# A hybrid decoder layer with 32 experts: startup, routing, expert output pieces and stores are reordered

## The chip, the cores and the metric

The program runs on one core of a Trainium2 chip. The metric is the device time of one execution in microseconds (us). A measurement of this kernel can tell about 0.2% from no change.

## What is computed

The reference is one decoder layer on 256 tokens of width 1024, all in float32. Cut to what matters:

```python
for l in range(DEPTH):
    h = rmsnorm(x, attn_norm_g[l], NORM_EPS)
    proj = h @ w_in[l]
    u, q_swa, k_swa, v_swa, q_mem, gate_logits = jnp.split(proj, offs, axis=-1)
    y_ssm = s5_branch(u, ...)
    y_swa = swa_branch(...)
    mem_h = rmsnorm(mem, mem_norm_g[l], NORM_EPS)
    ...
    y_mem = mem_branch(...)
    gates = jax.nn.sigmoid((gate_logits + b_gate[l]).astype(jnp.float32))
    merged = (gates[:, :, 0] * (y_ssm @ w_br_ssm[l])
              + gates[:, :, 1] * (y_swa @ w_br_swa[l])
              + gates[:, :, 2] * (y_mem @ w_br_mem[l]))
    x = x + merged @ w_out[l]
    x = x + moe_ffn(rmsnorm(x, ffn_norm_g[l], NORM_EPS), ...)
```

`moe_ffn` takes the 4 best of 32 experts for each token. An expert is `act @ w2[e] + b2[e]`, where `act` comes from `hid = t @ w1[e] + b1[e]` (1024 by 2048) by a clamped, gated product of its even and odd columns; `w2[e]` is 1024 by 1024. The weights of all 32 experts are 402.7 MB of float32, and every byte has to come from HBM once.

## The kernel before

The program is one hand-written stream for each engine, tied together by semaphores. Nothing reorders it: an engine runs its instructions as they stand in its block of the code. PSUM is used as eight banks; the list `JOBS` (with `ROUTING`) says which product goes to which bank, and a job waits until its bank's last user has emptied it (`begin`, `end`, `wait_emptied`).

**Startup.** SP loads x in two tiles of 128 tokens, then the block of w_in for `u` in four parts. ScalarE's queue loads the small parameters: three gain vectors into `gprm` (24 rows), the state-space parameters, gate biases and two more gains into `prm` (74 rows). TensorE runs 8 transposes of the identity that only keep it busy (`keep_clock`), transposes `gprm` (job `gparam`), runs 6 more such fillers, transposes the 16 blocks of x (jobs `xT00` to `xT11`), then `prm` (job `param`), and begins `first_products` (L970). VectorE and ScalarE multiply the gains in while they empty the banks to `hT`.

**The mixers** follow, to about 312 us. The change doesn't touch them. TensorE is busy nearly all that time, and the weight blocks of a ring of four come well ahead.

**Routing.** After the output projection (L1184), TensorE transposes the residual for the router, computes logits of the second token tile (`logits(1, ...)`, L1199), gathers (`first_gather`, L1217), counts places (`second_places`), and runs two groups of 6 fillers. VectorE picks the experts (`choose`), which needs the finished logits, and then builds the one-hot columns that the last gather before the experts needs.

**The experts.** Each expert has four units of `w_mlp1` and two of `w_mlp2`. A unit is 2 MB: 128 partitions by 16 KB. There are places for ten units (`units`), filled in turn. SP loads unit u into the place of unit u-10 once TensorE has used that one (`used`, or `y_full` for an expert's last unit). TensorE takes the units in order: `first_matrix` (L1303) waits for each unit in `arrived`, then adds the bias (L1315); VectorE and ScalarE form `act_sb` (64 tokens in 2 halves of 64 partitions by 512 columns); `act_transposes` (L1323) turns it with four 128 by 128 transposes; `second_matrix` (L1338) multiplies by `w_mlp2`; `scatter` (L1354) adds the result into four PSUM banks `acc`. All 192 units go through once, since no expert has more than 64 tokens here. In the view of `w_mlp1` a partition's 16 KB is one piece of HBM (`(j p i) n`, two rows of 8 KB). In that of `w_mlp2` it is two pieces of 8 KB (`q=2`, `i=2` rows of 4 KB each).

**The end.** After the last scatter TensorE reads the largest count, goes round a loop of three passes whose body is skipped (L1438 to L1440), drains, and sets `acc_full`. VectorE waits for that, adds the residual for four pieces of 128 by 512 (L1916), and SP stores each (L507). VectorE and SP have been through their own copies of that loop before.

## Time and profile before

| | |
|---|---|
| median of three runs | 1280.94 us (1280.16 to 1281.85) |
| the profiled execution | 1281.63 us |
| its span | 1279.9 us, so 1.7 us lie around it |
| TensorE busy (matmuls) | 1221.8 us, 95% |
| VectorE, ScalarE, GpSimd busy | 22%, 16%, 7% |
| granted TensorE clock | 0.997 of full speed |
| moved by DMA | 452.90 MB in 71208 packets, mean 354 GB/s |

A profile is read here for what ends the last wait of a stage. That TensorE is busy for 95% of the span does not yet say that it is the bound: matmuls overlap, and a stage can have TensorE nearly full and still be paced by loads.

### The profile page before, as it was taken

The numbers are of one execution on the slowest core, as the hardware profiler recorded it, in microseconds if no ns is written. First come the engines' busy times: TensorE is split into PE (matmuls) and PEld (weight loads), VectorE is DVE, ScalarE is ACT, GpSimd is POOL, SyncE is SP. The second block draws the span as 40 slices with busy tenths as digits, with TensorE's granted clock in tenths as the row PEclk, the third lists the DMA queues.
The fourth block names the chain that finished last, engine by engine and source line by source line (L and its number), as shares of the span: only waits on it lengthen the run. The fifth ranks groups of instructions, "written<-read, shape, count | busy, mean of one in ns | idle before, by whom it ended". The sixth has DMA issues, their size and how long they took to land.

```text
span 1279.9 us, 14739 instructions
## 1 busy us (share of the span) xinstructions
PE 1221.8 (95%) x6153; PEld 561.0 (44%) x6153; DVE 280.8 (22%) x692; ACT 206.9 (16%) x420; POOL 92.2 (7%) x189
## 2 busy tenths in 40 slices
PE   8999999999999999999999999898999989898986
PEld 4447888887533333333333333333332323233321
DVE  4876126313211021010210101020110101010101
ACT  2215447500211001011010101000010101010100
POOL 1294800000200000000000000000000000000000
PEclk9999999999999999999999999999999999999999
DMA  9732428176889999999999999999999999999994
GB/s 309 253 132 81 155 43 311 68 278 215 328 351 405 415 428 426 426 425 426 426 425 425 424 425 425 425 426 426 427 426 426 426 426 425 425 424 425 426 424 173
DMA packets 71208, 452.90 MB, mean 354 GB/s; under 512 B 15286, under 2 KB 17416, under 8 KB 38376
## 3 DMA queue, kind: packets, MB, share of 16 engines
q1 hardware_dynamic: 70960, 451.92, 86.5%
q8 instruction: 51, 0.84, 0.3%
q14 instruction: 13, 0.11, 0.0%
q10 hardware_dynamic: 184, 0.04, 0.0%
HBM read 448.66 MB, written 1.05 MB: 351 GB/s over the span
## 4 chain that ended last, share of the span: by engine, by line
PE 60%; DMA 33%; SPq 2%; DVE 1%; ACT 1%; issue 1%; POOL 1%; PEldq 0%; ACTq 0%; DVEq 0%; PEld 0%; POOLq 0%
DMA arena<-in_w_mlp 33%; PE ps L1303 22%; PE ps L1101 10%; PE ps L1338 7%; PE ps L942 6%; PE ps L1277 3%; PE ps L1354 3%; PE ps L1184 2%; SPq L410 2%; PE ps L970 1%; PE ps L1315 1%; PE ps L1323 1%; PE ps L927 1%; PE ps L1382 1%; PE ps L1088 0%
## 5 line engine op out<-in xcount | busy, mean ns | idle before, releaser
L1303 PE MATMUL ps<-arena 128*64 128x512 f32 x2048 | 471.3, 600 | 25.1 <-DMA arena<-in_w_mlp 23.7
L1303 PEld LDWEIGHTS ps<-arena 128*64 128x64 f32 x2048 | 137.9, 137 | 305.6 <-issue 267.3
L1338 PE MATMUL ps<-arena 128*64 128x512 f32 x1024 | 232.5, 598 | 14.5 <-DMA arena<-in_w_mlp 14.5
L1861 DVE TENSOR_SCALAR arena<-ps 128x512 f32<-128x512 f32 x32 | 22.1, 692 | 764.7 <-PE ps L1315 764.7
L1101 PE MATMUL ps<-arena 128*128 128x256 f32 x704 | 155.4, 380 | 0.6 <-ACT arena L738 0.5
L1101 PEld LDWEIGHTS ps<-arena 128*128 128x128 f32 x704 | 132.6, 190 | 21.2 <-issue 3.7
L1338 PEld LDWEIGHTS ps<-arena 128*64 128x64 f32 x1024 | 70.2, 136 | 163.0 <-issue 141.5
L942 PE MATMUL ps<-arena 128*128 128x512 f32 x192 | 82.9, 592 | 0.0
L1277 PEld LDWEIGHTS ps<-arena 128*128 128x128 f32 x480 | 55.8, 191 | 24.3 <-issue 24.3
L1354 PE MATMUL ps<-sq,arena 64*128 64x512 f32 x256 | 63.6, 615 | 0.7 <-ACT sq L849 0.7
L1277 PE MATMUL ps<-arena 128*128 128x128 f32 x480 | 61.6, 281 | 0.0
L841 ACT COPY arena<-ps 128x512 f32<-128x512 f32 x32 | 18.8, 586 | 231.7 <-PE ps L1323 231.7
L942 PEld LDWEIGHTS ps<-arena 128*128 128x128 f32 x192 | 36.3, 190 | 45.0 <-issue 45.0
L849 ACT COPY sq<-ps 128x512 f32<-128x512 f32 x32 | 18.8, 586 | 169.1 <-PE ps L1338 169.1
L845 ACT ACTIVATE arena<-arena 128x512 f32<-128x512 f32 x32 | 20.2, 631 | 150.3 <-DVE arena L1861 150.3
L1354 PEld LDWEIGHTS ps<-sq,arena 64*128 64x128 f32 x256 | 22.0, 186 | 41.8 <-issue 40.2
L859 ACT COPY arena<-ps 128x512 f32<-128x512 f32 x16 | 9.4, 586 | 172.3 <-PE ps L1382 172.3
L836 ACT COPY arena<-ps 128x512 f32<-128x512 f32 x32 | 18.8, 586 | 110.7 <-PE ps L1277 105.2
L1315 PE MATMUL ps<-arena 32*64 32x512 f32 x256 | 34.8, 613 | 0.0
L1184 PE MATMUL ps<-arena 128*128 128x512 f32 x64 | 28.1, 593 | 0.0
L638 ACT COPY arena<-ps 128x512 f32<-128x512 f32 (+2 forms) x44 | 21.8, 557 | 23.3 <-PE ps L927 10.2
L1323 PEld LDWEIGHTS ps<-ident,arena 128*128 128x128 f32 x128 | 13.4, 140 | 26.0 <-issue 26.0
(222 smaller groups left out, 692.6 us busy)
## 6 DMA issues: line engine op xcount, KB each, us to landing
arena<-in_w_mlp SPq DMA_DIRECT2D x192, 2048.0 KB, 40.3
arena<-in_w_in SPq DMA_DIRECT2D x10, 2048.0 KB, 8.5
arena<-in_w_mem_kv SPq DMA_DIRECT2D x2, 2048.0 KB, 9.6
arena<-in_w_br_swa SPq DMA_DIRECT2D x2, 2048.0 KB, 12.3
arena<-in_w_out SPq DMA_DIRECT2D x2, 2048.0 KB, 8.6
arena<-in_w_in SPq DMA_DIRECT2D x4, 512.0 KB, 7.2
arena<-in_w_br_ssm SPq DMA_DIRECT2D x1, 2048.0 KB, 7.6
arena<-in_w_br_mem SPq DMA_DIRECT2D x1, 2048.0 KB, 8.3
```

Source lines behind the costliest of these rows:

```text
L410: sp.dma_start(toep[GCH * t:GCH * t + GCH, j, :, :, GCH * t:P], lag[32 * j:32 * j + GCH, :, :, 0:w]).then_inc(toep_in, 16)
L638: nc.scalar.copy(dst, src).then_inc(bank_free[BANK[name]], 1)
L942: ins = mm(o, lhs[:, k, P * t:P * t + P], w[:, k, :], start=(k == 0), stop=(k == KD - 1))
L1101: ins = mm(o[:, SEQ * c:SEQ * c + SEQ], w[:, k, P * ch:P * ch + P], rhs[:, k, :], start=(k == 0), stop=(k == kn - 1), skip_group_check=True)
L1184: ins = mm(o, merged[:, k, P * t:P * t + P], w[:, k, :], start=(k == 0), stop=(k == KD - 1))
L1277: ins = mm(ps[:, b, P * k:P * k + P], h2[:, t, P * (4 * n + k):P * (4 * n + k) + P], onehot[:, t, :], start=(t == 0), stop=(t == TT - 1), ...
L1303: ins = mm(ps[SLOTS * h:SLOTS * h + SLOTS, H0 + n, :], hgT[:, k, SLOTS * par:SLOTS * par + SLOTS], w[:, 512 * q:512 * q + 512], start=(k = ...
L1315: ins = mm(ps[SLOTS * h:SLOTS * h + SLOTS, H0 + n, :], bias_row[rows, par, :], b1_sb[rows, :], start=False, stop=True, skip_group_check=True)
L1323: ins = nc.tensor.transpose(ps[:, TB, P * (2 * n + j):P * (2 * n + j) + P], act_sb[:, par, n, P * j:P * j + P], ident[:, :])
L1338: ins = mm(ps[SLOTS * o:SLOTS * o + SLOTS, b, :], src[:, 2 * (q // 2) + i, SLOTS * (q % 2):SLOTS * (q % 2) + SLOTS], w[:, 512 * o:512 * o ...
L1354: mm(acc[t][h], scT[SLOTS * h:SLOTS * h + SLOTS, par, P * t:P * t + P], y_sb[SLOTS * h:SLOTS * h + SLOTS, :], start=False, stop=False, ski ...
L1861: V.tensor_scalar(hid_g, h[:, :, :, 0], LIMIT, None, ALU.min).then_inc(glu_in, 1)
```

## The change

It has five parts. (1) TensorE's start: 16 fillers first, then x's first tile, then `gparam`, then x's second tile; only the 8 rows of one gain are needed for that. The other two gains travel with `prm` (now 90 rows), which is transposed behind the fourth of the first products. ScalarE runs a small copy before it has anything to do, so that its function table is loaded then. VectorE's copy of the log steps moves behind its first two multiplies. (2) Routing: the two residual transposes go ahead of all of the second tile's logits, the second half of the gather goes behind them, and one group of 6 fillers is dropped. (3) `w_mlp2` is read in 16 KB pieces, as `w_mlp1` is. (4) So that the rows fit, `act_transposes` becomes 16 products of 64 by 64 with the identity for each expert. (5) Each of the last scatter's four products signals by itself; VectorE adds into a place of its own, `out_sb`, and SP stores, ahead of the loop of passes on each engine.

```diff
-            w2v = w_mlp2.rearrange("e (u q p i) n -> e u p q (i n)", p=P, q=2, i=2)
+            w2v = w_mlp2.rearrange("e (u p i) n -> e u p (i n)", p=P, i=4)
...
+            def store_outputs(p):
+
+                for t in range(TT):
+                    for n in range(2):
+                        sp.wait_ge(out_ready, p * (2 * TT) + (2 * t + n + 1))
+                        sp.dma_start(out[P * t:P * t + P, 512 * n:512 * n + 512],
+                                     out_sb[:, t, 512 * n:512 * n + 512]).then_inc(out_done, 16)
+
+            store_outputs(0)
...
+                    store_outputs(p)
+                    sp.wait_ge(out_done, (p + 1) * (16 * 2 * TT))
+                    sp.sem_inc(again_stored, 1)
...
-            act.dma_start(gprm[0:8, :], attn_norm_g.rearrange("(k p) -> k p", p=P)).then_inc(gprm_in, 16)
-            act.dma_start(gprm[8:16, :], mem_norm_g.rearrange("(k p) -> k p", p=P)).then_inc(gprm_in, 16)
-            act.dma_start(gprm[16:24, :], ffn_norm_g.rearrange("(k p) -> k p", p=P)).then_inc(gprm_in, 16)
+            act.dma_start(gprm[:, :], attn_norm_g.rearrange("(k p) -> k p", p=P)).then_inc(gprm_in, 16)
...
+            act.dma_start(prm[74:82, :], mem_norm_g.rearrange("(k p) -> k p", p=P)).then_inc(prm_in, 16)
+            act.dma_start(prm[82:90, :], ffn_norm_g.rearrange("(k p) -> k p", p=P)).then_inc(prm_in, 16)
+            act.wait_ge(pool_step, 1)
+            nc.scalar.copy(gT_all[:, 8:24], half[:, :])
...
+            nc.scalar.copy(gT_all[:, 8:24], bank("param")[:, 74:90])
...
-            keep_clock(bank("xT00"), 8)
-            pe.wait_ge(gprm_in, 3 * 16)
-            transposes("gparam", [gprm[:, :]])
-            keep_clock(bank("xT00"), 6)
+            keep_clock(bank("xT00"), 16)
             for t in range(TT):
                 pe.wait_ge(x_in[t], 16)
                 for h in range(2):
                     transposes(f"xT{t}{h}", [xres[:, t, P * k:P * k + P] for k in range(4 * h, 4 * h + 4)])
-            pe.wait_ge(prm_in, 5 * 16)
-            pe.wait_ge(ldt_ready, 1)
-            transposes("param", [prm[:, :]])
+                if t == 0:
+                    pe.wait_ge(gprm_in, 16)
+                    transposes("gparam", [gprm[:, :]])
...
+                    if k == 1:
+                        pe.wait_ge(prm_in, 7 * 16)
+                        pe.wait_ge(ldt_ready, 1)
+                        transposes("param", [prm[:, :]])
...
-            logits(1, range(4), ("hT10",))
             residual_transposes("hT11", 1, (4, 5))
             residual_transposes("hT12", 1, (6, 7))
+            logits(1, range(4), ("hT10",))
+            logits(1, range(4, KD), ("hT11", "hT12"))
             first_gather(0, 1, YB)
-            logits(1, range(4, KD), ("hT11", "hT12"))
-            keep_clock(bank("hT10"), 6)
             second_places()
...
+                if not isinstance(eg, int):
+                    nc.tensor.transpose(ps[:, TB, 0:P], ident[:, :], ident[:, :])
                 for n in range(2):
-                    for j in range(2):
-                        ins = nc.tensor.transpose(ps[:, TB, P * (2 * n + j):P * (2 * n + j) + P],
-                                                  act_sb[:, par, n, P * j:P * j + P], ident[:, :])
+                    for j in range(4):
+                        for h in range(2):
+                            s, col = slice(SLOTS * h, SLOTS * h + SLOTS), SLOTS * (4 * n + j)
+                            ins = mm(ps[s, TB, col:col + SLOTS], act_sb[s, par, n, SLOTS * j:SLOTS * j + SLOTS],
+                                     ident[s, s], start=(n == 0 and j == 0), stop=(n == 1 and j == 3),
+                                     skip_group_check=True)
                 ins.then_inc(actT_full, 1)
...
-                                 src[:, 2 * (q // 2) + i, SLOTS * (q % 2):SLOTS * (q % 2) + SLOTS],
+                                 src[:, r, :],
...
-                        mm(acc[t][h], scT[SLOTS * h:SLOTS * h + SLOTS, par, P * t:P * t + P],
+                        ins = mm(acc[t][h], scT[SLOTS * h:SLOTS * h + SLOTS, par, P * t:P * t + P],
                            y_sb[SLOTS * h:SLOTS * h + SLOTS, :], start=False, stop=False,
                            skip_group_check=True)
+                        if final:
+                            ins.then_inc(acc_full, 1)
...
-            pe.drain().then_inc(acc_full, 1)
...
-            dve.wait_ge(ldt_in, 16)
-            V.tensor_copy(prm[32:48, :].rearrange("q (h s) -> q h s", h=2),
-                          ldt_raw[32:48, :].unsqueeze(2).broadcast_to([PAIRS, 2, STATE])).then_inc(ldt_ready, 1)
             wait_full(dve, "gparam")
-            link(V.tensor_copy(gT_all[:, :], bank("gparam")[:, 0:24]), bank_free[BANK["gparam"]], TURN["gparam"])
+            link(V.tensor_copy(gT_all[:, 0:8], bank("gparam")[:, 0:8]), bank_free[BANK["gparam"]], TURN["gparam"])
             for t in range(TT):
...
-                V.tensor_tensor(act_sb[:, par].rearrange("p n (i c) -> p n i c", i=2),
-                                hid_l.rearrange("p n (c i) -> p n i c", i=2),
-                                hid_s.rearrange("p n (c i) -> p n i c", i=2), ALU.mult).then_inc(act_ready, 1)
+                V.tensor_tensor(act_sb[:, par].rearrange("p n (i c) -> p n i c", i=4),
+                                hid_l.rearrange("p n (c i) -> p n i c", i=4),
+                                hid_s.rearrange("p n (c i) -> p n i c", i=4), ALU.mult).then_inc(act_ready, 1)
...
+            def outputs(p, first_pass):
+
+                if not first_pass:
+                    dve.wait_ge(out_done, p * (16 * 2 * TT))
+                for t in range(TT):
+                    for n in range(2):
+                        c = slice(512 * n, 512 * n + 512)
+                        dve.wait_ge(acc_full, p * (2 * TT) + (2 * t + n + 1))
+                        V.tensor_tensor(out_sb[:, t, c], acc[t][n], xres[:, t, c], ALU.add).then_inc(out_ready, 1)
+
             moe(0, True)
+            outputs(0, True)```

Three places show how the streams stand. On TensorE, at the start of the program, before:

```order
L920 MATMUL ps<-ident 128x128 [waits consts]
L920 MATMUL ps<-ident 128x128 x7
L927 MATMUL ps<-ident,arena 128x24 [waits gprm_in]
L920 MATMUL ps<-ident 128x128 x6
L927 MATMUL ps<-ident,xres 128x128 [waits x_in0]
L927 MATMUL ps<-ident,xres 128x128 x7
L927 MATMUL ps<-ident,xres 128x128 [waits x_in1]
L927 MATMUL ps<-ident,xres 128x128 x7
L927 MATMUL ps<-ident,prm 128x74 [waits ldt_ready,prm_in]
L970 MATMUL ps<-arena 128x512 [waits bank_free1,u_part_in0]
L970 MATMUL ps<-arena 128x512 [waits bank_free3]
```

The same place now:

```order
L929 MATMUL ps<-ident 128x128 [waits consts]
L929 MATMUL ps<-ident 128x128 x15
L936 MATMUL ps<-ident,xres 128x128 [waits x_in0]
L936 MATMUL ps<-ident,xres 128x128 x7
L936 MATMUL ps<-ident,arena 128x8 [waits gprm_in]
L936 MATMUL ps<-ident,xres 128x128 [waits x_in1]
L936 MATMUL ps<-ident,xres 128x128 x7
L976 MATMUL ps<-arena 128x512 [waits bank_free1,u_part_in0]
L976 MATMUL ps<-arena 128x512 [waits bank_free3]
L976 MATMUL ps<-arena 128x512 x2
L936 MATMUL ps<-ident,prm 128x90 [waits ldt_ready,prm_in]
```

`gparam` moved from ahead of x to between x's tiles, and `param` moved behind the fourth of the first products. The waits for the bank that VectorE empties (`bank_free1`, `bank_free3`) now stand right behind the transposes.

On TensorE, in the routing of the second token tile, before (L1217 gathers, L1199 computes logits, L927 transposes the residual, L1227 and L1228 count places, L920 fills):

```order
L1217 MATMUL ps<-arena 128x128 [waits h2_ready,onehot0_ready,bank_free7,bank_free6]
L1217 MATMUL ps<-arena 128x128 x3
L1199 MATMUL ps<-arena 128x32 [waits bank_free5,bank_free3]
L1199 MATMUL ps<-arena 128x32 x3
L927 MATMUL ps<-ident,xres 128x128 [waits bank_free4,bank_free0]
...
L1217 MATMUL ps<-arena 128x128 x4
L1199 MATMUL ps<-arena 128x32 [waits bank_free2,bank_free4]
L1199 MATMUL ps<-arena 128x32 x3
L920 MATMUL ps<-ident 128x128 x6
L1227 MATMUL ps<-chosen,before_bf 128x32 [waits chosen_ready]
```

The same place now (the same lines are L1227, L1209, L936, L1237 and L929):

```order
L1227 MATMUL ps<-arena 128x128 [waits h2_ready,onehot0_ready,bank_free7,bank_free6]
L1227 MATMUL ps<-arena 128x128 x3
L936 MATMUL ps<-ident,xres 128x128 [waits bank_free4,bank_free0]
...
L1209 MATMUL ps<-arena 128x32 [waits bank_free5,bank_free3]
L1209 MATMUL ps<-arena 128x32 x3
L1209 MATMUL ps<-arena 128x32 [waits bank_free2,bank_free4]
L1209 MATMUL ps<-arena 128x32 x3
L1227 MATMUL ps<-arena 128x128 x4
L1237 MATMUL ps<-chosen,before_bf 128x32 [waits chosen_ready]
```

The logits now end four gather products earlier, and those four stand where the fillers did.

On SP, at the end of the program, now (before, the four stores were the last rows ahead of the closing branch, behind the loop):

```order
L440 DMA arena<-in_w_mlp 128x4096 [waits used] x4
L480 DMA layer_out<-arena 128x512 [waits out_ready] x4
L485 TENSOR_LOAD count [waits count_ready]
L485 ISA x2
L486 UNCONDITIONAL_BRANCH
```

The stores moved ahead of the load of the count and of the loop's branches, which so come behind them.

## Rows read from the trace of the kernel before

**Rows 1.** Windows of the experts' stage; columns: window, length, engines' busy us, TensorE clock, DMA share, GB/s

```profile
352.00:356.00 4.00, 4.00 (x20) 1.37 (x21) 2.77 (x12) 0.81 (x2) 0.00 (x0) 1.00 0.01 2
356.00:400.00 44.00, 41.98 (x209) 15.94 (x206) 7.63 (x19) 5.73 (x9) 0.00 (x0) 1.00 0.99 411
400.00:404.00 4.00, 4.00 (x13) 1.07 (x13) 0.00 (x0) 0.00 (x0) 0.00 (x0) 0.65 1.04 442
404.00:408.00 4.00, 4.00 (x20) 1.20 (x18) 0.00 (x0) 0.00 (x0) 0.00 (x0) 0.92 0.84 322
...
420.00:720.00 300.00, 300.00 (x1488) 109.42 (x1486) 41.84 (x97) 30.42 (x51) 0.00 (x0) 1.00 1.01 425
720.00:1250.00 530.00, 493.40 (x2398) 175.87 (x2396) 67.08 (x159) 47.69 (x80) 0.00 (x0) 1.00 1.01 425
```

**Rows 2.** Waits over the whole span: us in total, times, longest

```profile
PE ps L1303 <- DMA arena<-in_w_mlp: 23.7, 21, 1.8
...
PE ps L1338 <- DMA arena<-in_w_mlp: 14.5, 18, 1.2
```

**Rows 3.** Windows: 2 KB pieces; then a slow, a fast and a slow stretch

```profile
44.00:48.00 4.00, 4.00 (x11) 1.77 (x10) 3.97 (x2) 0.69 (x1) 0.00 (x0) 1.00 1.05 386
1029.00:1039.00 10.00, 10.00 (x50) 3.23 (x52) 0.00 (x0) 0.59 (x1) 0.00 (x0) 1.00 0.99 415
1039.00:1057.00 18.00, 13.90 (x66) 4.38 (x60) 2.67 (x4) 1.22 (x2) 0.00 (x0) 1.00 1.01 431
...
1115.00:1125.00 10.00, 10.00 (x54) 4.40 (x52) 0.00 (x0) 0.89 (x2) 0.00 (x0) 1.00 0.99 418
```

**Rows 4.** Timeline of TensorE's start: start us, us, instructions [idle <-releaser]

```profile
1.74 1.97 PE L920 MATMUL ps<-ident 128*128 128x128 f32 x8 [1.74 <-POOL ident L529]
6.02 0.30 PE L927 MATMUL ps<-ident,arena 24*128 24x24 f32 x1 [2.31 <-DMA arena<-in_ffn_norm_g]
...
7.58 3.62 PE L927 MATMUL ps<-ident,xres 128*128 128x128 f32 x16
...
11.12 14.44 PE L970 MATMUL ps<-arena 128*128 128x512 f32 x32
```

**Rows 5.** The source view of x's loads (L374)

```profile
DMA to landing us min/median/max: 3.7/4.1/4.5
```

**Rows 6.** Chain that ended last, in the routing: start us, us, what

```profile
344.50 0.81 PE ps L1199 x8
...
345.79 0.89 PE ps L1217 x8
...
350.20 2.02 PE ps L1217 x16
```

**Rows 7.** Groups of TensorE by form: shapes xcount, busy us, mean ns; idle before

```profile
L1026 PE MATMUL ps<-arena 128*64 128x32 f32 x128 | 4.3, 224 | 0.1
...
L1199 PE MATMUL ps<-arena 128*128 128x32 f32 x32 | 3.8, 268 | 0.0
...
L1077 PE MATMUL ps<-arena 64*32 64x128 f32 x128 | 2.0, 271 | 0.0
```

**Rows 8.** Chain again, at one expert's transposes of `act_sb`

```profile
383.64 0.59 PE ps L1323 x4
```

**Rows 9.** Timeline of the end: last scatter, VectorE's adds, SP's stores

```profile
1267.88 1.99 PE L1354 MATMUL ps<-sq,arena 64*128 64x512 f32 x8 [0.69 <-ACT sq L849]
...
1274.66 2.48 DVE L1916 TENSOR_TENSOR xres<-ps,xres 128x512 f32<-128x512 f32 x4 [23.31 <-PEq L1443]
1275.38 2.13 SPq L507 DMA_DIRECT2D layer_out<-xres  x4
```

**Rows 10.** Source views of the loop of passes: durations ns, first and last start us

```profile
L477 SPq TENSOR_LOAD <-count x1: 498/498/498, 1231.5 to 1231.5; - x1
...
L478 SPq ALU_OP  x3: 33/33/50, 1233.0 to 1234.4; - x3
...
L1440 PEldq COMPARE_BRANCH  x3: 221/232/3800, 1269.0 to 1274.1; - x3
```

37 lines of the change are left out of this document (16 added, 21 removed).

## The prediction, made before the changed kernel had run

> **What bounds the kernel now.** I read the windows of the stages first, then the waits, then the two ends of the program. From 420 us on, the DMA engines are full (share 1.01) and move 425 GB/s; TensorE is without a gap until 720 us and then has 493.4 busy us in 530 [rows 1]. So it first works off the ten units that were loaded ahead and then runs at the pace of the loads: 38.2 us of waits for `in_w_mlp` [rows 2]. The reader should see that from 420 us to the end of the loads nothing but bytes and their rate counts. That stretch holds two thirds of the program, and TensorE's 95% there is no bound. Before it, TensorE sets the pace: at 352 to 356 us the DMA engines do nothing (2 GB/s), since all ten places are full until the first unit is used, and at 404 to 408 us they fall to 322 GB/s once more [rows 1]. So a microsecond taken from TensorE before about 407 us starts the paced stretch a microsecond earlier, and one taken from it inside is worth nothing. Behind the last load, about 12 us are again a chain of single steps.
>
> **Startup.** Before, TensorE has 8 fillers from 1.74 us, waits until 6.02 us for the third gain, runs 6 fillers, and begins the 16 transposes of x at 7.58 us; the first product starts at 11.12 us [rows 4]. A transpose takes 3.62/16 = 0.23 us [rows 4]. Now 16 fillers last from 1.74 to 1.74 + 16 x 0.23 = 5.4 us. x's tiles are the first loads that SP issues and land 3.7 and 4.5 us after that [rows 5], so the first is there. Then 16 transposes and `gparam` (3.6 + 0.2) end at 9.2 us. The first product needs VectorE's copy and multiply, which begin when `gparam` is done at 7.4 us, so they are covered by the second tile's transposes. That is 11.1 - 9.2 = 1.9 us earlier. `param`, which was ahead of the first product in both sums, now comes 2 us into the products for 0.2 us: **1.7 us** gained. ScalarE's table load only has to be over before the fifth step of the products; nothing interrupted those 32 records before (14.44 us, 0.45 each [rows 4]), so its move is worth nothing on the path. Two more small loads now stand in `prm_in`, but ScalarE's queue issues nine loads as before, and TensorE asks for them no earlier than it did. Everything to 312 us hangs on TensorE or on work that starts from its results, so the 1.7 us pass through.
>
> **Routing.** On the chain stand four gather products of 0.89 us between the halves of the logits [rows 6]. Now the transposes fill the wait for the residual, both halves of the logits follow, and those gather products move behind, where TensorE waited for VectorE's choice with fillers. The choice then starts 0.9 us earlier, and so does the gather at 350.20. The transposes now come without the 0.81 us of logits ahead of them [rows 6], but the wait that these covered is that for the last residual add, and it ends as the first gather does. **0.9 us.** Dropping six fillers costs nothing, as the gather products take their place.
>
> **The 64 by 64 products.** Four transposes took 0.59 us [rows 8]. Sixteen products are 32 records. The nearest row by load and stream is L1026 (128 by 64, 32 columns), 4.3/128 = 34 ns a record; L1077, whose small tiles run beside each other, takes 2.0/128 = 16 ns [rows 7]. So 32 records take 0.5 us at best and 1.1 us by the nearest row. I take 1.1, so +0.5 us for each expert. Only the block before 407 us counts, that of the first expert: **-0.5 us**. The others are covered by TensorE's slack; how far that cover goes is the first rival.
>
> TensorE: Matmul & The Clock Gate of the Trainium skill (Part 1, on the gap between matmuls) says that with hardware decoding off the sequencer spends about 62 ns on each MATMUL. By that 32 records would take 2.0 us, 1.4 more than before, and the time would come to about 1281 us by the count of rival (a). L1077 has 16 ns in this trace, so the measurement decides and the sum doesn't use it.
>
> **16 KB pieces.** From 720 to 1240 us the rate has one low in every 29.6 us, which is one expert: ten microseconds at 416 GB/s, and 431 between. There are sixteen such lows; one and its neighbour, and one three experts on, stand in [rows 3]. Two units of `w_mlp2` are 4.19 MB, which is ten microseconds; so the lows are `w_mlp2`, the only units in 8 KB pieces. At 416 they take 10.08 us, at 431 9.73 us: 0.35 us an expert. Experts 2 to 31 are loaded in the full stretch, so 30 x 0.35 = **10.5 us**. That is the upper end. It is also what I take, since after the change a unit of `w_mlp2` is the same transfer as one of `w_mlp1`: 2 MB in one block, 128 pieces of 16 KB. The lower end is zero, if the lows have a cause other than the piece. Between them lies a fixed cost for each piece: 2 KB pieces ran at 386 GB/s [rows 3], which is 84.9 ns a piece on each of 16 engines, an 8 KB piece takes 315.1, and the line through both saves 8.1 ns for each 16 KB, 3.9 us in all (8 pieces, 60 units).
>
> DMA: Bandwidth & Descriptors of the Trainium skill (Specifications) states that transfers of 512 B or more are enough for line rate. By that rule 8 KB and 16 KB are alike, and this term would be zero, which is the third rival; the trace has 386, 416 and 431 GB/s for 2, 8 and 16 KB pieces, so it speaks against the rule here.
>
> **The end.** The last scatter starts at 1267.88 us, but VectorE's adds only at 1274.66, behind TensorE's loop of passes, whose first branch alone takes 3.8 us [rows 9, 10]. Now the first add can start at about 1268.7 us, behind the first product. Four adds take 2.48 us [rows 9], so they end at 1271.2. Before, the span ended 2.8 us behind the last add (1277.1 to 1279.9), of which I count 0.4 for the close, an estimate; by the stores alone it would now end at 1274.0. But SP has its loop behind the stores, the last of which is issued by about 1271.8 (0.53 us each [rows 9]). Before, that took from 1231.5 to 1234.5 us, 3.0 us, out of sight [rows 10]. So SP is through at 1271.8 + 3.0 = 1274.8 us; TensorE at 1274.6, as before; VectorE, with a loop like SP's, at about 1274. With 0.4 us to close, the end is at 1275.2 instead of 1279.9 us: **4.7 us**. At best, with all loops out of the way, it would be 5.9 us; at worst, with a branch of 3.8 us on SP too, 1.0 us.
>
> **Sum.** 1.7 + 0.9 - 0.5 + 10.5 + 4.7 = 17.3 us from the profiled execution's 1281.6 us gives 1264.3 us. That execution is 0.7 us above the median of the runs, so I predict **1264.0 us**.
>
> **Rivals.** (a) TensorE becomes the bound. Of its 38.2 us of waits the faster loads take 10.5, which leaves 27.7, or 0.87 us for each expert; the block of 16 products may last 0.59 + 0.87 = 1.46 us, 46 ns a record. If neither the weight loads hide nor the two 64 by 64 tiles run beside each other, a record takes about 108 ns: half of L1199's 3.8/32 = 119 ns for 128 columns to load [rows 7], and as much to stream. Then the block is 3.5 us, and the program gains 32 x 2.9 = 93 us of TensorE's work, of which 38 go into waits: 1281 + 55 - 2.6 - 4.7 = 1329 us. It is slower than before from 63 ns on. With the loads in line but the streams beside each other, 59 ns, it would be 32 x 0.44 = 14 us over the forecast, 1278 us, the edge of no change. Against both stand the nearest rows, 16 and 34 ns. Chance 0.05 for the first and 0.03 for the second. (b) SP's or VectorE's first branch stalls like TensorE's did, as it must jump over the code of the body: the end gains 1.0 us, 1267.7 us. For it: TensorE's 3.8 us. Against: SP's own loop of 3.0 us had a body too. Chance 0.15. (c) The lows are not the piece's: 1274.5 us. Chance 0.1. (d) The piece has only its fixed cost: 1270.6 us. Chance 0.1. (e) The change at the start or in the routing doesn't do what it says, as the bank waits take the place of the gain: 1266.6 us, inside the range.
>
> **How the numbers follow.** The forecast, 1261 to 1267 with (e) in it, has 0.57; (b) 0.15; (d) 0.1; (c) 0.1; (a) 0.05 and 0.03.  The range begins at the best end, 1.2 us under the forecast, and goes a further 1.7 us down: the clock granted from 400 to 408 us is 0.65 and 0.92 [rows 1], which is 3.4 us at the lower level of 1.2 GHz, and that need not come again. It ends just above (d): 1260.5 to 1271.5 us. It leaves (a) and (c) out. About 0.2%, 2.6 us, can be told from no change. Faster 0.92, same 0.03, slower 0.05.
>
> **What would show it.** The first product's block starts near 9.2 us, and the first product of the experts 2.6 us earlier. The ten-microsecond lows are gone and the full stretch is at 430 GB/s; packets fall by about 8200. The 32 records of the new products take about 1.1 us, and TensorE still waits for `in_w_mlp`. The first add starts within 1 us of the last scatter's start, and SP's loop stands behind the stores. The prediction fails if those waits go to zero (a), if the rate stays at 425 (c), or if the span ends over 5 us behind the last store's issue (b).

## The result, and the profile after

The changed kernel runs in 1272.51 us (median of 4 runs, 1271.33 to 1275.0) beside 1280.7 us (4 runs, 1280.16 to 1281.85) of the kernel before: a ratio of 0.9935, 95% interval 0.9921 to 0.9949. It is faster, as forecast, but by 8.2 us instead of 16.9, and it lies 1.0 us above the range. The profiled execution took 1271.33 us with a span of 1269.6, so 10.3 us less than the one of before; the sum below is made between these two.

Its windows over the paced stretch (columns as in [rows 1]):

```profile
408.00:412.00 4.00, 4.00 (x48) 1.86 (x46) 0.00 (x0) 0.59 (x1) 0.00 (x0) 1.00 0.99 348
420.00:720.00 300.00, 300.00 (x1768) 114.24 (x1768) 42.26 (x91) 29.18 (x49) 0.00 (x0) 1.00 1.01 428
720.00:1200.00 480.00, 460.87 (x2674) 173.16 (x2668) 71.18 (x154) 44.73 (x75) 0.00 (x0) 1.00 1.01 427
```

From 420 us on the rate went from 425 to 427 GB/s, where the forecast had 430 [rows 1]. That is most of the miss; the rest is taken apart below. The packets fell by 8185, as forecast. TensorE is still not the bound; its waits for the experts' weights fell from 38.2 [rows 2] to 22.4 us (the forecast had 27.7):

```profile
PE ps L1312 <- DMA arena<-in_w_mlp: 17.5, 15, 1.3
PE ps L1351 <- DMA arena<-in_w_mlp: 4.9, 8, 1.2
```

TensorE's start in the timeline, to be held against [rows 4]:

```profile
1.75 3.41 PE L929 MATMUL ps<-ident 128*128 128x128 f32 x16 [1.75 <-POOL ident L535]
5.00 1.04 PE L936 MATMUL ps<-ident,xres 128*128 128x128 f32 x8
5.97 0.22 PE L936 MATMUL ps<-ident,arena 8*128 8x8 f32 x1
6.12 1.09 PE L936 MATMUL ps<-ident,xres 128*128 128x128 f32 x8
7.97 3.70 PE L976 MATMUL ps<-arena 128*128 128x512 f32 x8 [0.76 <-DMA arena<-in_w_in]
11.51 0.24 PE L936 MATMUL ps<-ident,prm 90*128 90x90 f32 x1
```

The first product starts 3.15 us earlier than the 11.12 us of [rows 4], not 1.9: each of x's transposes takes 0.13 us, where it took 0.23. What the product waits for now is the first part of `w_in`.

The chain in the routing, beside [rows 6]:

```profile
340.15 0.89 PE ps L1227 x8
341.04 0.55 PE ps L936 x4
341.59 1.72 PE ps L1209 x16
...
346.13 2.02 PE ps L1227 x16
```

The last gather starts at 346.13 us instead of 350.20, 4.07 us earlier; the start and the routing together gave that.

The end in the timeline, beside [rows 9]:

```profile
1260.92 1.99 PE L1367 MATMUL ps<-sq,arena 64*128 64x512 f32 x8 [0.69 <-ACT sq L858]
...
1262.08 2.48 DVE L1928 TENSOR_TENSOR arena<-ps,xres 128x512 f32<-128x512 f32 x4 [16.60 <-PE ps L1367]
1262.80 2.55 SPq L480 DMA_DIRECT2D layer_out<-arena  x4
```

The adds start 1.16 us behind the scatter (6.8 before), but from the scatter's start to the end of the span it is 8.7 us, where it was 12.0: 3.3 us are gained, not 4.7. So the 10.3 us are 4.1 to the experts' start, 3.3 at the end and 2.9 between, which is what the pieces gave less the longer products.

### The profile page after: what moved, and what is told of

The parts are those of the page before. It is cut to its first block, busy times and chain, and to the rows that moved or that the text cites. A ratio compares the mean times of both kernels' runs of the same rounds, so it can differ in the third digit from the quotient of the medians.

```text
span 1269.6 us, 16524 instructions
## 1 busy us (share of the span) xinstructions
PE 1232.1 (97%) x7045; PEld 577.4 (45%) x7045; DVE 293.7 (23%) x692; ACT 207.3 (16%) x422; POOL 92.5 (7%) x189
## 3 DMA queue, kind: packets, MB, share of 16 engines
HBM read 448.66 MB, written 1.05 MB: 354 GB/s over the span
## 4 chain that ended last, share of the span: by engine, by line
PE 70%; DMA 24%; SPq 2%; DVE 1%; ACT 1%; POOL 1%; issue 1%; DVEq 0%; ACTq 0%; POOLq 0%
PE ps L1312 26%; DMA arena<-in_w_mlp 23%; PE ps L1351 10%; PE ps L1111 10%; PE ps L951 6%; PE ps L1286 4%; PE ps L1367 4%; PE ps L1194 2%; PE ps L1336 2%; SPq L412 2%; PE ps L1324 1%; PE ps L976 1%; PE ps L1397 1%; PE ps L936 1%; DMA arena<-in_w_in 0%
## 5 line engine op out<-in xcount | busy, mean ns | idle before, releaser
L1312 PE MATMUL ps<-arena 128*64 128x512 f32 x2048 | 469.6, 599 | 19.0 <-DMA arena<-in_w_mlp 17.5
L1312 PEld LDWEIGHTS ps<-arena 128*64 128x64 f32 x2048 | 138.7, 137 | 293.5 <-issue 267.7
L1351 PE MATMUL ps<-arena 128*64 128x512 f32 x1024 | 232.1, 598 | 5.0 <-DMA arena<-in_w_mlp 4.9
L1351 PEld LDWEIGHTS ps<-arena 128*64 128x64 f32 x1024 | 69.0, 136 | 153.6 <-issue 139.9
L951 PE MATMUL ps<-arena 128*128 128x512 f32 x192 | 82.9, 592 | 0.0
L1367 PE MATMUL ps<-sq,arena 64*128 64x512 f32 x256 | 63.6, 615 | 0.7 <-ACT sq L858 0.7
L858 ACT COPY sq<-ps 128x512 f32<-128x512 f32 x32 | 18.8, 586 | 159.3 <-PE ps L1351 159.3
L1336 PEld LDWEIGHTS ps<-ident,arena 64*64 64x64 f32 x1024 | 32.3, 134 | 26.0 <-issue 26.0
L1367 PEld LDWEIGHTS ps<-sq,arena 64*128 64x128 f32 x256 | 22.0, 186 | 41.8 <-issue 40.2
L1336 PE MATMUL ps<-ident,arena 64*64 64x64 f32 x1024 | 36.7, 221 | 0.0
L1881 DVE TENSOR_TENSOR arena<-arena 128x512 f32<-128x512 f32 x32 | 35.0, 1094 | 1.1
```

The costliest lines, as they stand in the source:

```text
L951: ins = mm(o, lhs[:, k, P * t:P * t + P], w[:, k, :], start=(k == 0), stop=(k == KD - 1))
L1312: ins = mm(ps[SLOTS * h:SLOTS * h + SLOTS, H0 + n, :], hgT[:, k, SLOTS * par:SLOTS * par + SLOTS], w[:, 512 * q:512 * q + 512], start=(k = ...
L1336: ins = mm(ps[s, TB, col:col + SLOTS], act_sb[s, par, n, SLOTS * j:SLOTS * j + SLOTS], ident[s, s], start=(n == 0 and j == 0), stop=(n == ...
L1351: ins = mm(ps[SLOTS * o:SLOTS * o + SLOTS, b, :], src[:, r, :], w[:, 512 * o:512 * o + 512], start=(r == 0), stop=(r == KD - 1), skip_grou ...
L1367: ins = mm(acc[t][h], scT[SLOTS * h:SLOTS * h + SLOTS, par, P * t:P * t + P], y_sb[SLOTS * h:SLOTS * h + SLOTS, :], start=False, stop=Fals ...
L1881: V.tensor_tensor(act_sb[:, par].rearrange("p n (i c) -> p n i c", i=4), hid_l.rearrange("p n (c i) -> p n i c", i=4), hid_s.rearrange("p ...
```

## The experiments

Each ran beside the kernel before on the same chip; the two compare as ratios, and differences in us are between medians.

**Pieces and products apart.** `f_t4_8k` is the changed kernel with the pieces and the products of before; `f_t4_16k` has only the products undone, `f_p16_8k` only the pieces (these two do the same work but give another result); `after_again` is the changed kernel.

```diff
-            w2v = w_mlp2.rearrange("e (u p i) n -> e u p (i n)", p=P, i=4)
+            w2v = w_mlp2.rearrange("e (u q p i) n -> e u p q (i n)", p=P, q=2, i=2)
...
-                    for j in range(4):
-                        for h in range(2):
...
+                    for j in range(2):
+                        ins = nc.tensor.transpose(ps[:, TB, P * (2 * n + j):P * (2 * n + j) + P],
```

> The changed kernel with parts 3 and 4 undone: w_mlp2 again in 8 KB pieces, act_sb turned by four 128 by 128 transposes, its columns ordered as before. What is left are the start, the routing and the end. Theory A (a piece has a fixed cost of about 8 ns on a DMA engine, so the pieces are worth 3.8 us, and the 64 by 64 products cost under 1 us on the path): 1273.2 to 1275, that is 1280.7 less 4.1 at the front and 3.3 at the end, and 2 to 3 us above the changed kernel. Theory B (the pieces are worth the 10.5 us of the forecast and TensorE's new products or VectorE's slower multiply give 6 back): the same time for this one, but the next kernel tells. The rate from 480 to 1200 us should be 425.5 GB/s with lows of 416.

> The changed kernel with part 4 alone undone: w_mlp2 in 16 KB pieces, but four 128 by 128 transposes and the old column order. The rows of w_mlp2 then meet other columns of act, so this kernel computes another result than the reference in the experts' second product; all work and all bytes are the same. Theory A: 3.5 to 4 us below the kernel with 8 KB pieces, and 0.5 to 1 us below the changed kernel, about 1271. Theory B: about 10 us below the kernel with 8 KB pieces, 1264.

> The changed kernel with part 3 alone undone: 8 KB pieces with the sixteen 64 by 64 products, again with another result in the experts' second product. Theory A: 0.5 to 1 us above the kernel with transposes and 8 KB pieces, 1274.5 to 1276. Theory B: 5 to 6 us above it.

> The changed kernel unchanged, on the chip and in the rounds of the other three: 1272.5, within 1.5 us. Its runs spread over 3.7 us where before's spread over 1.7; if the spread comes from TensorE's clock, its slower profile shows more time at the lower level.

Beside 1281.74 us: 1275.25 (ratio 0.9944, 0.993 to 0.9958), 1271.67 (0.992, 0.9907 to 0.9934), 1274.13 (0.9941, 0.9927 to 0.9955) and 1273.22 us (0.9932, 0.9918 to 0.9945). The larger pieces are worth 3.6 us with the old transposes and 0.9 with the new products. In neither pair are they worth ten. The theory that the pieces gave ten microseconds and the products ate six falls. The small 0.9 has a reason of its own: four of the five runs of `f_p16_8k` have a mean clock of 0.998 or 0.999 and the five of `after_again` 0.996 or 0.997, which by the last section is worth up to 3.4 us. The profiled executions of the two (clock 0.996 and 0.997) are 3.9 us apart, 1277.07 against 1273.22, like the other pair.

**Which rate belongs to which piece.** The forecast read the ten slow microseconds in each 29.6 as the 8 KB pieces' own rate, 416, and the 431 between as that of 16 KB. If so, a kernel all in 8 KB runs at 416. `r_w1_8k` has `w_mlp1` in 8 KB, `r_all_8k` both matrices, and `r_all_4k` was to have both in 4 KB (all three with the same work, but another result). From `r_w1_8k`:

```diff
-            w1v = w_mlp1.rearrange("e (j p i) n -> e j p (i n)", p=P, i=2)
+            w1v = w_mlp1.rearrange("e (j q p) n -> e j p q n", p=P, q=2)
```

> The changed kernel with the units of w_mlp1 in 8 KB pieces and those of w_mlp2 in 16 KB ones (the rows of a unit then stand in another order than the products take them, so the values of the output differ, not the work). Fixed cost per piece (about 8 ns, as the forecast's rival (d) had it and as the first four runs bear out): 20 of an expert's 30 us now consist of the small pieces, so 16 more pieces an expert and engine, 30 experts: 16 x 30 x 8 ns = 3.8 us for each unit pair, times 2 as w_mlp1 has four units = 7.7 us, about 1281 us, stretch at 424 to 425 GB/s. The forecast's reading (8 KB runs at 416, 16 KB at 431): 20 us at 416 and 10 at 431 in place of 431 throughout: 20 x 30 x 0.036 = 21 us, about 1294 us.

> The changed kernel with every unit of the experts' weights in 8 KB pieces (rows in another order, so other output values, the same work). Fixed cost of 8 ns a piece: 24 more pieces an expert and engine in 30 experts, 5.8 us for w_mlp1's 16 and w_mlp2's 8 being 7.7 + 3.8 = 11.5 us in all, about 1284.5 us, the stretch at 422 GB/s without lows. The forecast's reading (8 KB = 416 GB/s): the whole stretch at 416, 385 MB in 925 us instead of 901: about 1297 us. If the size of a piece doesn't matter at all and only the mix of two sizes did: 1273 us.

> The changed kernel with every unit of the experts' weights in 4 KB pieces (rows in another order, so other output values, the same work). A unit has 32 pieces an engine instead of 8, six units an expert and 30 experts: 4320 more pieces on each engine, at 8 ns 34.6 us, about 1308 us, the stretch near 411 GB/s. If the cost of a piece shrinks with its size, so that the time of the stretch goes by bytes down to some size: under 1290 us.

Measured beside 1282.05 us: 1279.36 (0.9983, 0.9973 to 0.9992), 1284.14 (1.0017, 1.0008 to 1.0027) and 1292.43 us (1.0083, 1.0068 to 1.0098). A window of `r_all_8k`, like its neighbour of 240 us:

```profile
720.00:960.00 240.00, 227.56 (x1326) 86.19 (x1324) 37.46 (x84) 22.48 (x38) 0.00 (x0) 1.00 1.01 421
```

All 8 KB is 421 GB/s, not 416, and all 16 KB is 427, not 431. `r_all_8k` has 48 more pieces an expert and engine than the changed kernel, 1440 in all (its expectation counts 24, but the 11.5 us it gets are those of 48), and is 10.9 to 11.6 us slower than its two medians: 7.6 to 8.1 ns a piece. `r_all_4k` came out 16 us under its expectation, and its count of packets from 720 to 1200 us says why:

```profile
DMA packets 34011, 200.20 MB, mean 417 GB/s; under 512 B 1524, under 2 KB 1524, under 8 KB 17663
```

Only about 16,000 of the 32,000 large packets are under 8 KB. The two halves of a row of `w_mlp1` lie side by side at both ends and were moved as one, so only `w_mlp2` was in 4 KB pieces. Against `r_all_8k` that is 16 more pieces in a unit and engine, 960 in the 60 units, for 8.3 us: 8.6 ns a piece. `r_w1_8k`, with 960 more than the changed kernel, gives 6.4 to 7.1. So a cost of some 8 ns for each piece fits from 4 to 16 KB within what the medians can tell. The forecast's line through the 2 KB stretch had 8.1 ns, and that it comes so near is in part luck: it used 416 for 8 KB, and with 421 it gives 9.4 ns.

What the lows were shows in the kernel before when its packets are counted: here from 1092.5 to 1097.5 and, in the second fence, from 1097.5 to 1102.5 us.

```profile
DMA packets 266, 2.10 MB, mean 419 GB/s; under 512 B 16, under 2 KB 16, under 8 KB 16
```

```profile
DMA packets 215, 2.15 MB, mean 429 GB/s; under 512 B 16, under 2 KB 16, under 8 KB 16
```

The first window holds 7.9 KB a packet, so `w_mlp2` almost alone, at 419; the second holds 10 KB a packet, so the engines are passing back to `w_mlp1`, at 429. The window from 1087.5 to 1090 us, with both sizes (103 packets, 1.03 MB), is already at 413. The low begins as the first engines enter the small pieces, and the high as they leave them. `r_w1_8k` has the same low of ten microseconds, about 417, with the sizes exchanged, and again at the entry to the small pieces. So neither end of that swing is the lasting rate of a piece. That rate can be read in this kernel too, from windows that hold one size of weight packet only. From 1094 to 1097 us it is 8 KB, from 1104.5 to 1115.5 us 16 KB:

```profile
DMA packets 155, 1.26 MB, mean 421 GB/s; under 512 B 1, under 2 KB 1, under 8 KB 1
```

```profile
DMA packets 320, 4.72 MB, mean 429 GB/s; under 512 B 32, under 2 KB 32, under 8 KB 32
```

The swing itself comes from how a window counts: it takes a packet's bytes whole, at the packet's start. When the packets under way on the 16 engines shrink from 16 to 8 KB, fewer bytes start than move, and when they grow again, more. Worked out from the packets of the trace, in 1 us slices of the kernel before from 720 to 1200 us, the view's way gives 416 GB/s on the way into the small pieces and 435 on the way out. With each packet's bytes spread over its own duration, the same slices have 424.6 and 424.3, with 421.0 where only 8 KB packets move and 427.7 where only 16 KB ones do. The DMA engines did not slow down at the change of size, and the two lasting rates are those of `r_all_8k` and of the changed kernel.

**The start.** `s_start` is the kernel before with the start alone. `g_fill` is the kernel before with more fillers and nothing else:

```diff
-            keep_clock(bank("xT00"), 8)
+            keep_clock(bank("xT00"), 22)
```

> The kernel before with the start alone. The forecast had 1.7 us for it: 1280.3 us beside 1282.0. What the changed kernel's trace shows is 3.4 to 3.5 us by the o products: 1278.6 us, x's transposes 1.0 us for eight, first product near 8.0 us.

> The kernel before with 22 fillers instead of 8 ahead of the wait for the three gains, so that TensorE has no idle gap from 3.7 to 6.0 us; everything else stays. Theory 1 (x's transposes took 0.23 us each because TensorE had been idle ahead of them, and take 0.13 behind fillers): the fillers end at about 6 us, the 16 transposes take 2.1 us instead of 3.6, the first product starts 1.5 us earlier or as soon as its operands allow, 1280.5 us beside 1282.0. Theory 2 (they are slow for their place in time, up to some 10 us from the start, or because they are the first of their shape): 3.6 us as before, no gain, or 0.1 to 0.3 us later, 1282.1 us.

Beside 1281.66 us `s_start` took 1278.53 (0.9975, 0.9965 to 0.9984), 3.1 us less, and `g_fill` 1279.67 (0.9979, 0.997 to 0.9989), 2.0 us less. TensorE's start in `g_fill`:

```profile
1.75 4.75 PE L920 MATMUL ps<-ident 128*128 128x128 f32 x22 [1.75 <-POOL ident L529]
6.43 0.24 PE L927 MATMUL ps<-ident,arena 24*128 24x24 f32 x1
6.59 0.87 PE L920 MATMUL ps<-ident 128*128 128x128 f32 x6
7.30 1.91 PE L927 MATMUL ps<-ident,xres 128*128 128x128 f32 x16
9.41 0.28 PE L927 MATMUL ps<-ident,prm 74*128 74x74 f32 x1 [0.19 <-DMA prm<-in_mem_k_gain]
9.53 6.66 PE L970 MATMUL ps<-arena 128*128 128x512 f32 x15
```

With no gap ahead of them the 16 transposes take 1.91 us instead of 3.62, at nearly the same place in time. The source view has the single records in ns, of the kernel before and then of `g_fill`:

```profile
L927 PE MATMUL ps<-ident,xres x16: 421/421/421, 7.6 to 10.8; 128*128 128x128 f32 x16
```

```profile
L927 PE MATMUL ps<-ident,xres x16: 272/273/273, 7.3 to 8.9; 128*128 128x128 f32 x16
```

They start 0.21 us apart in the one and 0.11 in the other. So they were slow because TensorE had done only 8 fillers and then nothing for 2.31 us ahead of `gparam` [rows 4]; of the two, the gap and the small number of fillers, the runs do not single out one. The column of the granted clock reads 1.00 in both, but the traces hold no entry of the clock before 12.1 us in the kernel before, 4.8 in the changed kernel and 6.2 in `g_fill`. At just these times the records come to start twice as fast, which is the ratio of the two levels, so TensorE most likely ran at 1.2 GHz until then. In the kernel before the first product was still in the slow stretch: its second record starts 0.94 us behind its first (11.12 and 12.06 us), in the changed kernel 0.54. That is 0.4 us more than the 3.15, and the first gather of [rows 6], 3.46 us earlier now (343.61 and 340.15), agrees.

**The routing alone.** `rt_only` is the kernel before with this:

```diff
-            logits(1, range(4), ("hT10",))
             residual_transposes("hT11", 1, (4, 5))
             residual_transposes("hT12", 1, (6, 7))
+            logits(1, range(4), ("hT10",))
+            logits(1, range(4, KD), ("hT11", "hT12"))
             first_gather(0, 1, YB)
-            logits(1, range(4, KD), ("hT11", "hT12"))
-            keep_clock(bank("hT10"), 6)
```

> The kernel before with the routing's new order alone: transposes, both halves of the logits, then the second gather. Forecast: 0.9 us from the last o product to the experts' start, 1280.9 us beside 1281.8; as the changed kernel's trace reads, 0.6 us, 1281.2. If the reorder does nothing by itself: 1281.8. All of these are close to what the runs can tell apart; the row to read is the last gather, which started at 350.20 us.

1280.07 us beside 1281.54 (0.9988, 0.9978 to 0.9997). Its last gather starts at 349.28 us, 0.92 earlier than in [rows 6], but the residual add it all hangs on also came 0.31 us earlier (343.34 against 343.65). The reorder's own part is 0.6 us. The 1.5 us between the medians are more than the trace accounts for; this profiled execution lacks the stretch at the lower clock around 400 us that [rows 1] have. The timeline, from the residual add to the choice:

```profile
343.34 0.69 DVE L1774 TENSOR_TENSOR xres<-ps,xres 128x512 f32<-128x512 f32 x1 [1.05 <-PE ps L1184]
...
346.55 0.25 DVE L1780 SCALAR_TENSOR_TENSOR arena<-ps,ss,br_bc 128x32 f32<-128x32 f32 x1 [1.50 <-PE ps L1199]
...
347.94 0.19 PE L1227 MATMUL ps<-chosen,before_bf 128*128 128x32 bf16 x1 [0.52 <-DVE chosen L1786]
```

From the end of the add to VectorE's first step of the choice it is 2.5 us, where the kernel before had 3.3 (344.34 to 347.60), so 0.7 of the forecast's 0.9; and from there to the products of the choice 1.39 instead of 1.26 us, which takes 0.1 of it back.

**Cheaper transposes with the large pieces.** `best_t4` gives half h of the first product's output the columns of 512 neighbouring hidden units, so that the two banks side by side make up a unit's 128 rows, and four transposes do for 16 KB pieces too:

```diff
-                            q = 2 * n + h
+                            q = 2 * h + n
...
+                for i in range(4):
+                    ins = nc.tensor.transpose(ps[:, TB, P * i:P * i + P],
+                                              act_sb[:, par].rearrange("p n c -> p (n c)")[:, P * i:P * i + P],
+                                              ident[:, :])
```

> A correct kernel with 16 KB pieces and only four transposes of 128 by 128: half h of the first matrix's output takes the columns of hidden units 512 h to 512 h + 511 (instead of every second block of 256), and the multiply writes its result with the two banks side by side, so that one transpose gives all 128 rows of a unit of w_mlp2. TensorE's block is 0.6 us instead of 1.1. Theory A (pieces worth 3.6 us, products 0.5 us before the stream starts and nothing after): 1272.7 us. If the products cost more than their first block, as the run with part 4 undone hints (1271.67 against 1273.22): 1271.7 us. If the 1.1 us block had cost nothing: 1273.2.

1271.1 us (0.9914, 0.9901 to 0.9928), 1.4 and 2.1 us less than the changed kernel's two medians (1272.51 and 1273.22); `f_t4_16k` was 0.8 and 1.5 us less. So the small products cost more than the 0.5 us of the forecast. One block of 1.08 us instead of 0.59 stands at 379.6 us, as the forecast had it. A second, the second expert's, stands at 410 us, where the loads are still short of their rate (348 GB/s from 408 to 412 us, above); it should count for the same reason, 1.0 us in all, but no run has it alone. The block behind these, at 1247 us, which the chain that ended last goes through, costs nothing. With the short block TensorE only waits for the load behind it, and the scatter that follows starts at the same time. The changed kernel, then `best_t4`:

```profile
1254.66 1.99 PE L1367 MATMUL ps<-sq,arena 64*128 64x512 f32 x8
```

```profile
1251.07 3.65 PE L1346 MATMUL ps<-arena 128*64 128x512 f32 x16 [0.58 <-DMA arena<-in_w_mlp]
1254.65 1.99 PE L1362 MATMUL ps<-sq,arena 64*128 64x512 f32 x8
```

What the medians show beyond 1.0 us is within what they can tell.

**The end.** `e_end` is the kernel before with the end alone. `best_both` is `best_t4` with each engine's loop of passes behind one branch and the count read ahead (`np_pe` and `np_all` follow below):

```diff
+            with sp.If(most > SLOTS):
...
+                with sp.Fori(1, PASSES) as p:
```

> The kernel before with the end alone: outputs per product into a tile of their own, SP's, TensorE's and VectorE's loops of passes behind them. The forecast had 4.7 us: 1277.3 us beside 1282.0. The changed kernel's trace shows 3.35 us from the last scatter to the end: 1278.7 us. From the last scatter's start to the end 8.7 us, SP's loop as the last.

> The correct kernel with four transposes and 16 KB pieces (best_t4), and in it the loops of further passes behind one branch each (as no expert has more than 64 tokens, none of it runs), with the count read ahead: by SP before its stores, by TensorE before its last second matrix, by VectorE before its adds. If SP's loop of 3.3 us and its load of the count (0.8 us) are the end, as the changed kernel's trace reads: the end follows the last store's landing or TensorE's branch, 1.5 to 2 us earlier, 1269.4 us beside 1271.1. If TensorE's branch of 3.4 us over the skipped code decides (it ended 0.5 us before SP): 0.5 to 1 us, 1270.3 us.

`e_end` took 1278.14 us beside 1281.66 (0.9974, 0.9963 to 0.9985), 3.5 us less. `best_both` took 1270.5 (0.9911, 0.9898 to 0.9925), which can't be told from `best_t4`: my reading that SP's loop alone was the end fell. The source view of SP's stores has the reason. First the changed kernel, then `best_both`; in [rows 9]'s kernel the same view has 2.1/2.2/2.3:

```profile
DMA to landing us min/median/max: 2.7/3.0/4.3
```

```profile
DMA to landing us min/median/max: 2.4/2.7/4.0
```

The last store is issued at 1264.9 us in the changed kernel and lands 4.3 us later, at 1269.2, behind SP's loop, which is through at 1268.7. In `best_t4` it is the other way round: the last store lands by 1268.8 us, and the last branch of SP's loop comes behind it:

```profile
L486 SPq COMPARE_BRANCH  x3: 40/45/54, 1267.5 to 1268.9; - x3
```

So there are two ends within half a microsecond of each other, and `best_both` took away only one. The DMA view of the changed kernel from 1263 us to the end:

```profile
GB/s 99 0 0 37 360 348 360 348 75 12 25 236 397 360 410 323 348 434 372 360 373 459 348 286 37 25 25 25 87 12 0 12 25 25 12 0 0 0 0 0
...
q1 hardware_dynamic: 576, 1.05, 43.7%
q8 instruction: 2, 0.03, 2.0%
q14 instruction: 2, 0.02, 0.6%
```

Four instruction fetches stand among the stores, and behind the bulk there is a tail of about 1.6 us, mostly at 12 to 25 GB/s, which is what one engine of the sixteen moves at most (427/16 = 27). So I took the loops away, from TensorE alone (`np_pe`) and from all engines (`np_all`):

```diff
-            with pe.Fori(1, PASSES) as p:
-                with pe.If(most > p * SLOTS):
-                    pe.wait_ge(out_ready, 2 * TT * p)
-                    moe(p, False)
```

> The correct kernel with four transposes and 16 KB pieces (best_t4), without TensorE's loop of further passes (none of it runs here, as no expert has more than 64 tokens; with other inputs the output would lack them). The end after the last scatter's start was 8.5 us in best_t4 and 8.1 with SP's loop guarded, and the last store took 3.7 and 4.0 us to land, where the kernel before had 2.3. Theory F (instruction fetches of about 1 us each, four of them from 1262 us on, that the jump over the loops' code calls for, stand on one DMA engine in front of the output's pieces): those of TensorE are gone, the last store lands within 3 us, 1270.3 us beside best_t4's 1271.1 on the median. Theory S (the last store is slow because its data come in four separate issues while the engines are cold, or for another cause): 3.7 to 4.0 us as before, 1271.1 us.

> The same without the loops of further passes on all engines (none of them runs here). Theory F: no fetch among the stores, the last store lands in 2.3 us as in the kernel before, the end after the last scatter's start is 8.5 - 1.6 = 6.9 us, 1269.4 us. Theory S: the last store lands in 3.7 to 4.0 us, the end stays at 8.1 to 8.5 us, 1270.7 to 1271.1 us.

Beside 1281.54 us: 1270.53 (0.9914, 0.9898 to 0.9931) and 1267.88 us (0.9896, 0.988 to 0.9913). Without TensorE's loop the `q8` fetches are gone and the last store lands in 3.3 us, by 1268.2; SP's loop, through at 1268.6 us, is then the end (1269.0). Without any loop no fetch is left and the stores land as before the change:

```profile
L480 SPq DMA_DIRECT2D layer_out<-arena x4: 332/336/352, 1261.1 to 1262.9; - x4
...
DMA to landing us min/median/max: 2.1/2.2/2.3
```

From the first add to the end it is 5.2 us (1260.42 to 1265.6) where `best_t4` has 7.3, `best_both` 6.9 and `np_pe` 6.6. So the 2.1 us are the price of the loops as a whole, of SP's own time in its loop and of the fetches among the stores: SP's loop taken away alone gives 0.4, TensorE's alone 0.7. The fetches of TensorE were there in the kernel before as well, at 1269.9 and 1273.5 us, ahead of its stores.

**A version that keeps the loops.** In `best_jump` the rest of the first pass stands twice on each engine, once with the loops behind it and once without, so that the jump over their code comes ahead of the rest, at a time when all wait for loads:

```diff
+                with pe.If(most > SLOTS):
+                    rest()
+                    with pe.Fori(1, PASSES) as q:
+                        with pe.If(most > q * SLOTS):
+                            pe.wait_ge(out_ready, 2 * TT * q)
+                            moe(q, False)
+                with pe.If(most <= SLOTS):
+                    rest()
```

> A correct kernel for all inputs, made from the one with four transposes and 16 KB pieces: on each engine the rest of the first pass now stands twice, once with the loops of further passes behind it, inside a branch taken when an expert has more than 64 tokens, and once in a branch without them. The jump over the loops' code is thus made ahead of the rest: by TensorE and ScalarE before the last pair of experts, by VectorE before its adds and by SP before its stores, while all four have to wait for loads anyway. Theory F, borne out by the run without any loop (last store landed in 2.1 to 2.3 us, 1267.88 us): no fetch among the stores, from the last scatter's start to the end 6.4 us instead of 8.5, 1268.5 to 1269 us beside 1271.1. If TensorE's jump of 3.4 us ahead of the last pair isn't covered by its waits for loads there (some 4 us): up to 3 us of it come back, 1271 us.

1269.75 us (0.9905, 0.9891 to 0.9919), 2.8 us under the changed kernel and the fastest kernel here that still has the further passes. Its end:

```profile
1258.46 1.99 PE L1375 MATMUL ps<-sq,arena 64*128 64x512 f32 x8 [0.69 <-ACT sq L862]
1259.62 2.48 DVE L1947 TENSOR_TENSOR arena<-ps,xres 128x512 f32<-128x512 f32 x4 [17.05 <-PE ps L1375]
1260.34 2.12 SPq L480 DMA_DIRECT2D layer_out<-arena  x4
```

The span ends at 1264.9, 6.4 us behind the scatter's start: the 8.7 of the changed kernel less 2.3. TensorE's branch, now at 1188 us, takes 6.3 us there, and TensorE stands idle for 3.0 of them. That costs nothing: the last scatter starts 5.5 us behind the end of the last load in this kernel as in `best_t4`. Against `best_t4`, where the end alone should give 2.1 us, the medians show 1.4, with the spread that the last section tells of.

## Why the prediction was wrong, step by step

**The pieces: the step that failed.** "At 416 they take 10.08 us, at 431 9.73 us" took the trough and the crest of a swing for the lasting rates of two sizes, and from it the upper end, 10.5 us. The swing is one of the count in the windows, which take a packet whole at its start. Measured: 427.4 and about 421 GB/s, some 8 ns a piece, 3.6 us in all by the pair with the old transposes. The prediction's own line through 2 and 8 KB pieces had 8.1 ns and 3.9 us; it stood there as rival (d) with a chance of 0.1. The argument for the upper end, that a unit of `w_mlp2` becomes the same transfer as one of `w_mlp1`, was right, but neither size's rate had been read from a stretch that holds it alone. DMA: Bandwidth & Descriptors of the Trainium skill (Specifications), by which 512 B are enough for line rate, is at odds with these runs too: 421 and 427 GB/s lie 1.5% apart and are told apart in the time (1.0017 against 0.9935).

**The start** was mis-sized the other way: 1.7 forecast, 3.1 us measured. The bank dependences were right, and so was the cover of VectorE's work; the transposes' 0.23 us was a price of the few fillers and the idle gap that the change removes, and should not have been carried over. The wait ended on the landing of `w_in`, which the sum had not looked at.

**The routing**: right in its chain, 0.6 instead of 0.9 us.

**The products**: a block took 1.08 us, the 34 ns a record of the nearest row. Not counted was that the loads are still short of their rate at the second expert's block, which makes it most likely another 0.5 us. TensorE did not become the bound (a).

**The end**: 4.7 forecast, 3.3 in the profile and 3.5 us in the run of its own. From the last scatter's start the sum had 3.9 us to the last store's issue, 3.0 for SP's loop and 0.4 to close. Measured were 4.5 us to the issue, 3.3 for the loop and the count's load ahead of it, 0.5 more until the last store had landed, and 0.4. So the path over SP's loop was nearly right, and in `e_end` the loop was the last thing, as forecast (through at 1275.5 us of 1276.0). What the sum left out was that a store lands later with instruction fetches among its pieces; in the changed kernel that came last. Rival (b) had a stall of SP or VectorE; it was TensorE's branch again (3362 ns), which cost nothing itself but put its fetches among the stores.

With the measured terms the sum would have been 3.1 + 0.6 - 1.0 + 3.6 + 3.5 = 9.8 us from 1281.6, or 1271.8 us; the profiled execution has 1271.3. The median is 1.2 us higher, for a reason that the last section makes likely. A slip of the forecast itself was small: 1264.3 less 0.7 is 1263.6, not 1264.0.

## What to carry to other kernels

Read a rate for a transfer size from a stretch that holds only that size, with the packets counted in it. A periodic swing in the windows tells where sizes change, not what each size runs at, since a window counts whole packets at their start. A duration that was measured behind an idle gap is not the duration after the gap is filled. And when stores are moved up to the end of another engine's work, look which instruction fetches come there: a jump over code that isn't run is paid where it stands, so put it where everyone waits for something else.

## What the hardware showed that was not expected

Two executions of one kernel can differ in one place most of all. When TensorE has worked off the units that were loaded ahead, most executions have it at a lower granted clock for a few microseconds: of the 18 profiled ones 8 have about 6.8 us of it between 394 and 405 us, 7 have 3.4 and 3 have none. The windows of the changed kernel in its second run (`after_again`), then of `best_jump`:

```profile
396.00:400.00 4.00, 4.00 (x9) 0.96 (x9) 0.00 (x0) 0.00 (x0) 0.00 (x0) 0.52 1.06 451
400.00:404.00 4.00, 4.00 (x14) 1.24 (x12) 0.00 (x0) 0.00 (x0) 0.00 (x0) 0.62 0.52 221
```

```profile
396.00:400.00 4.00, 4.00 (x18) 1.20 (x18) 0.00 (x0) 0.00 (x0) 0.00 (x0) 1.00 1.01 430
400.00:404.00 4.00, 4.00 (x20) 1.29 (x18) 0.00 (x0) 0.00 (x0) 0.00 (x0) 1.00 0.97 397
```

A clock of 0.52 and 0.62, so 6.9 of these 8 us at the lower of the two levels, 1.2 GHz, costs 3.4 us of TensorE's work, and the loads fall behind meanwhile (221 GB/s), since their places come free late. In the profiled execution of the changed kernel the same windows have 0.66 and 0.91, 1.7 us, as much as before the change [rows 1]. In five runs of `best_jump` the one at a mean clock of 0.999 took 1266.57 us, and those at 0.995 and 0.996 took 1268.86 to 1269.99. So medians of four or five runs carry up to 3 us of this draw, which is as much as several of the differences above. It does not explain every difference: the changed kernel's run at 1275.0 us has the same mean clock, 0.996, as its run at 1272.81. What makes an execution draw the one or the other was not found.

A multiply on VectorE that reads every fourth element took 1.10 us where every second took 0.69 (L1881, and L1867 before, 128 x 512). It was off the path here.
